# A hybrid attention and recurrence layer: the moving sums formed on GpSimd early on and kept in DRAM

**Profile.** One profiled execution on the slowest core, in us unless ns is written; L12 is line 12 of the kernel. 1 busy time (PEld: TensorE's weight loads), 2 busy tenths in 40 slices (PEclk: granted clock), 3 DMA queues, 4 the chain that ended last, 5 costly groups with the idle time before them and its releaser, 6 DMA issues.

```text
span 1034.9 us, 12973 instructions
## 1 busy us (share of the span) xinstructions
PE 1010.9 (98%) x4642; PEld 837.1 (81%) x4642; DVE 674.8 (65%) x777; ACT 473.3 (46%) x694; POOL 616.4 (60%) x374
## 2 busy tenths in 40 slices
PE   8999999999999999999979999999999999999996
PEld 6888888888888888877867788787887878888885
DVE  5745665104655654757887787878778488839755
ACT  4155445212555456475738476574846741102022
POOL 4653434457344433544488999999999734385223
PEclk9999999999999999999999999999999999999999
DMA  8143334565524211435452534435243788937012
GB/s 328 61 144 115 126 104 147 181 225 172 171 80 143 82 49 44 146 119 214 146 162 89 153 92 143 124 121 157 88 138 88 240 294 324 337 103 285 1 61 102
DMA packets 64629, 152.59 MB, mean 147 GB/s; under 512 B 6848, under 2 KB 7232, under 8 KB 64448
## 3 DMA queue, kind: packets, MB, share of 16 engines
q1 hardware_dynamic: 55936, 129.78, 37.9%
q10 hardware_dynamic: 8640, 22.11, 5.5%
HBM read 110.98 MB, written 40.89 MB: 147 GB/s over the span
## 4 chain that ended last, share of the span: by engine, by line
PE 82%; DVE 6%; POOL 6%; issue 3%; ACT 2%; DMA 1%; SPq 0%; DVEq 0%; ACTq 0%; POOLq 0%
PE proj L828 13%; PE proj L830 13%; PE proj L829 13%; PE proj L1015 6%; PE proj L1021 5%; PE proj L1019 5%; POOL w_lo L727 4%; PE aux L828 3%; PE aux L830 3%; PE aux L829 3%; PE aux L892 3%; PE aux L874 2%; PE proj L1130 1%; PE proj L1129 1%; PE aux L1130 1%
## 5 line engine op out<-in xcount | busy, mean ns | idle before, releaser
L692 POOL TENSOR_SCALAR w_hi<-raw 128x1024 fp32r<-128x1024 f32 (+1 forms) x46 | 60.8, 1323 | 256.2 <-PE proj L828 202.1
L828 PE MATMUL proj<-xt_hi,w_hi 128*128 128x512 f32 x480 | 193.8, 404 | 1.6 <-DVE xt_lo L1542 1.5
L830 PE MATMUL proj<-xt_hi,w_lo 128*128 128x512 f32 x480 | 187.9, 392 | 0.0
L829 PE MATMUL proj<-xt_lo,w_hi 128*128 128x512 f32 x480 | 187.8, 391 | 0.0
L727 POOL TENSOR_TENSOR w_lo<-raw,w_hi 128x512 fp32r<-128x512 f32 x66 | 126.4, 1919 | 4.4
L695 POOL TENSOR_TENSOR w_lo<-raw,w_hi 128x1024 fp32r<-128x1024 f32 (+1 forms) x46 | 124.4, 2705 | 3.8
L830 PEld LDWEIGHTS proj<-xt_hi,w_lo 128*128 128x128 f32 x480 | 90.1, 188 | 19.8
L828 PEld LDWEIGHTS proj<-xt_hi,w_hi 128*128 128x128 f32 x480 | 90.3, 188 | 17.8 <-DVE xt_lo L1542 2.4
L829 PEld LDWEIGHTS proj<-xt_lo,w_hi 128*128 128x128 f32 x480 | 90.4, 188 | 14.1
L1015 PE MATMUL proj<-xt_hi,w_hi 128*128 128x512 f32 x224 | 87.9, 392 | 1.5 <-POOL w_lo L727 1.5
L1021 PE MATMUL proj<-xt_hi,w_lo 128*128 128x512 f32 x224 | 87.3, 390 | 0.0
(11 more groups left out here) (193 smaller groups left out, 2462.6 us busy)
## 6 DMA issues: line engine op xcount, KB each, us to landing
raw<-stream SPq DMA_DIRECT2D x52, 512.0 KB, 4.2
presum_a<-stream SPq DMA_DIRECT2D x42, 256.0 KB, 2.9
sums<-presum_a SPq DMA_DIRECT2D x42, 256.0 KB, 2.0
raw<-sums SPq DMA_DIRECT2D x38, 256.0 KB, 2.7
spill<-part ACTq DMA_DIRECT2D x16, 512.0 KB, 2.8
merges<-stage_out ACTq DMA_DIRECT2D x32, 256.0 KB, 3.4
raw<-stream SPq DMA_DIRECT2D x31, 256.0 KB, 2.7
raw_half<-stream SPq DMA_DIRECT2D x21, 256.0 KB, 2.8
```

The costliest lines, as they stand in the source:

```text
L692: nc.gpsimd.tensor_scalar(hi, raw[:, raw_slot, cols], 1.0, 0.0, ALU.mult, ALU.add)\
L828: begun = nc.tensor.matmul(bank, wh, mov_hi, start=first, stop=False)
L829: nc.tensor.matmul(bank, wh, mov_lo, start=False, stop=False)
L830: return begun, nc.tensor.matmul(bank, wl, mov_hi, start=False, stop=last)
```

**Old kernel.**

| | before |
|---|---|
| median of three runs | 1034.65 us (1034.17 to 1036.53) |
| the profiled execution's own time | 1036.68 us |
| its span in the profile | 1034.9 us |
| PE busy | 1010.9 us (98%) |
| DVE busy | 674.8 us (65%) |
| POOL busy | 616.4 us (60%) |
| ACT busy | 473.3 us (46%) |
| mean granted TensorE clock | 0.996 |
| chain that ended last | PE 82%, DVE 6%, POOL 6%, issue 3%, ACT 2%, DMA 1% |

**Task.**

```python
proj = einsum('bsd,de->bse', x, w_in) + b_in
q, k, v, g_attn, x_rnn, g_rnn, m_attn, m_rnn = split(proj)
attn = window_attention(rope(q), rope(k), v, sink) * silu(g_attn)
xc = centred_depthwise_conv(x_rnn)                       # width 4
rnn = bidirectional_rglru(xc) * silu(g_rnn)              # a forward and a backward scan
merged = sigmoid(m_attn) * (attn @ w_branch_attn) + sigmoid(m_rnn) * (rnn @ w_branch_rnn)
x = layernorm(alpha * x + merged @ w_out + b_out) * gain + shift
```

**Change tried.** GpSimd forms t1 to t4 in place in the first load of x, one pair of k-slices after each split of the weight units 2 to 5. SyncE stores the eight slices to a DRAM tensor `moving`. The sums of weights start two units later (6 instead of 4). From block 1 on t1, t2 and t4 are loaded from `moving` straight into what becomes their low part, in six pieces of half a quarter, t3 in two; ScalarE copies to the high part, VectorE subtracts in place. The buffer of the second x, its loads and VectorE's sums are gone, and with them the wait of the `raw_half` loads for `t_split`. The second product of the first pair waits for four pieces, the fourth for six. In block 2 the recurrence's `scan_input` stands before the low parts of t3.

```diff
 N_SLOTS = 6
-FIRST_PRESUM = 4
+FIRST_PRESUM, FIRST_T = 6, 2
 BY_ACT = tuple(7 * q + i for q in MERGES[:-1] for i in (4, 5, 6))
...
             padded = allot(stage, "padded", [P, SEQ + HOLE])
-            with ExitStack() as build:
-                x_again = allot(build, "x_again", [P, 2, 2, SEQ])
             early = allot(stage, "early", [P, 3, HALF])
...
                     load(u, u % 2, u * UNIT)
+                if FIRST_T < u <= FIRST_T + KT // 2:
+                    k = u - 1 - FIRST_T
+                    sp.wait_ge(t_made, 4 * (k + 1))
+                    for j in (k, k + KT // 2):
+                        sp.dma_start(moving[:, j, :], x_raw[:, j, :]).then_inc(t_stored, 16)
                 for q, part in PRESUMS[u - 1]:
...
                 load(UNITS[name], UNITS[name] % 2, *COLS[name])
-            def load_again(k):
-                if k < 2:
-                    for i in range(2):
-                        sp.wait_ge(spilled[i], 16 * (1 + 4 * N_GROUPS))
-                else:
-                    sp.wait_ge(t_split, k - 1)
-                for j in range(2):
-                    sp.dma_start(x_again[:, k % 2, j, :], x_t[:, k + j * KT // 2, :])\
-                        .then_inc(x_again_landed[k % 2], 16)
+            def load_t(step):
+
+                t, c = t_steps[step]
+                if step == 0:
+                    sp.wait_ge(attn_split, 2 * N_HEADS + 2)
+                    sp.wait_ge(t_stored, 16 * KT)
+                if t == 1 and c == 0:
+                    sp.wait_ge(filled[branch_bank(1, 3)], FILLS["branch", 1, 3] + 1)
+                home, k, cols = t_home[t]
+                ks = slice(2 * c, 2 * c + 2)
+                sp.dma_start(home[3][:, ks, :], moving[:, k + 2 * c:k + 2 * c + 2, cols]).then_inc(t_landed[step], 16)
             for name in NAMES_B[:10]:
                 load_unit(name)
-            load_again(0)
-            load_again(1)
+            for step in range(6):
+                load_t(step)
             for name in NAMES_B[10:]:
                 load_unit(name)
-            load_again(2)
-            load_again(3)
+
+            def raw_half_free():
+                for i in range(2):
+                    sp.wait_ge(spilled[i], 16 * (1 + KT // 2 * N_GROUPS))
             def load_half(n):
...
                 if n < N_SLOTS:
-                    sp.wait_ge(*((unit_split, UNITS["x", 4] + 3) if slot < 4 else (t_split, KT // 2)))
+                    if slot < 4:
+                        sp.wait_ge(unit_split, UNITS["x", 4] + 3)
+                    else:
+                        raw_half_free()
                 else:
...
                 if b == PLAIN:
-                    sp.wait_ge(t_split, KT // 2)
+                    raw_half_free()
                 else:
...
                     sp.wait_ge(filled[0], FILLS["x", PLAIN + 1] + 1)
-                for dst, k in ((t3[3], 2 * c), (t3[2], 2 * c + KT // 2)):
-                    sp.dma_start(dst[:, ks, :], x_t[:, k:k + 2, second_half]).then_inc(t3_landed[c], 16)
+                sp.dma_start(t3[3][:, ks, :], moving[:, ks, second_half]).then_inc(t3_landed[c], 16)
             for i in range(3):
...
                         gate_weights_half(gates_of)
+            def moving_sums(k):
+
+                if k == 0:
+                    pool.wait_ge(x_split, KT)
+                x0, x1 = x_raw[:, k, :], x_raw[:, k + KT // 2, :]
+                nc.gpsimd.tensor_tensor(x0[:, first_half], x0[:, second_half], x0[:, first_half], ALU.subtract)\
+                    .then_inc(t_made, 1)
+                pool.wait_ge(t_made, 4 * k + 1)
+                nc.gpsimd.tensor_tensor(x0[:, second_half], x1[:, second_half], x0[:, second_half], ALU.subtract)\
+                    .then_inc(t_made, 1)
+                pool.wait_ge(t_made, 4 * k + 2)
+                nc.gpsimd.tensor_tensor(x1[:, second_half], x1[:, second_half], x0[:, first_half], ALU.subtract)\
+                    .then_inc(t_made, 1)
+                pool.wait_ge(t_made, 4 * k + 3)
+                nc.gpsimd.tensor_tensor(x1[:, first_half], x1[:, first_half], x1[:, second_half], ALU.subtract)\
+                    .then_inc(t_made, 1)
+
             for n in range(2):
...
                 ring(u, u, u % 2, u % 2)
+                if FIRST_T <= u < FIRST_T + KT // 2:
+                    moving_sums(u - FIRST_T)
                 for q, part in PRESUMS[u]:
...
                         pe.wait_ge(freed[0], FILL_P[0] + 1)
-                        pe.wait_ge(t_split, KT // 2)
+                        pe.wait_ge(t_split, 4)
                     product(q, i, c, t1, True)
...
                     pe.wait_ge(early_done, 4 * q + 1)
+                    if q == 0:
+                        pe.wait_ge(t_split, 6)
                     product(q, i, a, t2, False)
...
             def attention_hi(g, h, half):
+                if g == 0:
+                    act.wait_ge(t_stored, 16 * KT)
                 act.wait_ge(attn_gated, h * 2 + (g * 2 * HEADS + half + 3))
...
                 act.dma_start(states[:, b * SEQ:(b + 1) * SEQ], square[:, :]).then_inc(state_stored, 16)
-            def t_high(k):
-                for i, (src, dst) in enumerate(((x_again[:, k % 2, 0, first_half], t1_hi),
-                                                (x_again[:, k % 2, 1, second_half], t2_hi),
-                                                (x_again[:, k % 2, 1, first_half], t4_hi))):
-                    act.wait_ge(t_summed, 3 * k + i + 1)
-                    copy(dst[:, k, :], src).then_inc(t_hi_done, 1)
+            def t_high(step):
+                t, c = t_steps[step]
+                ks = slice(2 * c, 2 * c + 2)
+                act.wait_ge(t_landed[step], 16)
+                copy(t_home[t][0][0][:, ks, :], t_home[t][0][3][:, ks, :]).then_inc(t_hi_done, 1)
             def t3_high(c):
-                act.wait_ge(t3_step, c + 1)
+                act.wait_ge(t3_landed[c], 16)
                 ks = slice(2 * c, 2 * c + 2)
...
                 if b == 2:
-                    t_high(2)
+                    t_high(3)
                 if not last_one:
...
                 if b == 2:
-                    t_high(3)
+                    t_high(4)
+                    t_high(5)
                 if last_one:
...
                     t_high(1)
+                    t_high(2)
                 if m is None:
...
                 if m is not None:
+                    if b == 2:
+                        t3_high(0)
                     early_copy(m, 1)
...
                     if b == 2:
-                        t3_high(0)
+                        t3_high(1)
                     high_weights(m, 6)
-                    if b == 2:
-                        t3_high(1)
                     early_copy(m, 2)
...
                 tt(square[:, :], state[0][:, :], silu_g[:, :], ALU.mult).then_inc(rnn_done, 1)
-            def t_sums(k):
-
-                dve.wait_ge(x_again_landed[k % 2], 32 * (k // 2 + 1))
-                x0, x1 = x_again[:, k % 2, 0, :], x_again[:, k % 2, 1, :]
-                tt(x0[:, first_half], x0[:, second_half], x0[:, first_half], ALU.subtract).then_inc(t_summed, 1)
-                dve.wait_ge(t_summed, 3 * k + 1)
-                tt(x1[:, second_half], x1[:, second_half], x0[:, first_half], ALU.subtract).then_inc(t_summed, 1)
-                dve.wait_ge(t_summed, 3 * k + 2)
-                tt(x1[:, first_half], x1[:, first_half], x1[:, second_half], ALU.subtract).then_inc(t_summed, 1)
-
-            def t_low(k):
-
-                x0, x1 = x_again[:, k % 2, 0, :], x_again[:, k % 2, 1, :]
-                for i, (src, (hi, lo, _, _)) in enumerate(((x0[:, first_half], t1), (x1[:, second_half], t2),
-                                                     (x1[:, first_half], t4))):
-                    dve.wait_ge(t_hi_done, 3 * k + i + 1)
-                    last = tt(lo[:, k, :], src, hi[:, k, :].bitcast(f32), ALU.subtract)
-                last.then_inc(t_split, 1)
-
-            def t3_sums(c):
-
+            def t_low(step):
+
+                t, c = t_steps[step]
+                hi, lo, _, plain = t_home[t][0]
                 ks = slice(2 * c, 2 * c + 2)
-                dve.wait_ge(t3_landed[c], 32)
-                tt(t3[3][:, ks, :], t3[2][:, ks, :], t3[3][:, ks, :], ALU.subtract).then_inc(t3_step, 1)
+                dve.wait_ge(t_hi_done, step + 1)
+                tt(lo[:, ks, :], plain[:, ks, :], hi[:, ks, :].bitcast(f32), ALU.subtract).then_inc(t_split, 1)
             def t3_low(c):
...
                         dve.wait_ge(merge_stored[at_out], 32 * d + 16 * (number // 2))
+                    if d == 0 and number < 2:
+                        for i in range(2):
+                            dve.wait_ge(spilled[i], 16 * (1 + KT // 2 * N_GROUPS))
                     if d and number < 2:
...
                     twin_sum(m, 0)
-                if b == 2:
-                    t_sums(2)
                 if not last_one:
...
                 if b == 2:
-                    t_low(2)
```

(21 more changed lines are left out.)

**Outcome.** About level: a run takes 0.47% more time than it did.

The changed kernel takes 1039.81 us (median of four runs, 1039.43 to 1040.3) against 1034.66 us before: ratio 1.0047, 95% interval 1.0035 to 1.0059. It is 5.2 us slower.

The account below looks back on a forecast made before the run. TensorE was taken to bound the kernel nearly everywhere, so only its gaps could be won: 6.5 us of gaps plus 1 us of clock less 0.7 us of new waits, 6.8 us, giving 1027.8 us, range 1024.5 to 1032.5.

Parts of the forecast that it names:

- the price of the sixteen early sums: From 30 to 110 us: sixteen GpSimd subtractions, 20.6 us, should fit between the weight splits; nothing charged in the forecast.
- The way to the other side: Early sums collide with VectorE's softmax steps and delay weight splits; TensorE loses 10 us, ending near 1038 us; slower: 0.10.
- The gain: From 515 to 560 us: earlier scan inputs win TensorE's gaps and some clock, 6.8 us in all after new waits.
- gaps from 515 to 560 us: TensorE is busy 37.97 of 45 us there; 6.5 of the 7.0 us of gaps counted as won.
- 1 us of clock: From 515 to 560 us the mean granted clock is 0.96, costing up to 1.8 us; 1 us counted as won.
- new waits on pieces of t: Waits that the change adds for pieces of t: 0.7 us taken off the gain.
- The scan inputs: VectorE's inputs to the recurrence's scans, at 526.42 us before, need only the roots and should start some 10 us sooner.

Follow-up runs that it names:

- the early half: Only GpSimd's moving sums, their stores to DRAM and the weight sums starting at unit 6, added to the kernel before: 1044.48 us, ratio 1.0096.

**Why the prediction was wrong.**

**The main cause.** The kernel is 5.2 us slower because GpSimd's early sums, and the weight splits that they push back, hold up VectorE's chain of small instructions for the decay constants, which stands ahead of the first q rotation. Nine of these take 8.71 us in place of 1.89, the rotation starts 9.5 us late, TensorE stands 6.0 us waiting for its result and then runs at a granted clock of 0.50 from 58.8 to 64.4 us. With the chain moved behind the first attention group, and nothing else changed, the kernel took 1030.96 us in place of 1039.81; the same move in the kernel before changed nothing (1035.03 beside 1034.79 us).

**The step that failed** is the price of the sixteen early sums. The prediction put it at nothing in its sum, because GpSimd was idle 38 of the 80 us from 30 to 110 while TensorE never stopped, so that the sums should fit between the splits. They do fit on GpSimd, and in that stretch the profile shows no wait of TensorE for a weight split. But they cost 9.7 us: with the sums and their stores alone added, the kernel before took 1044.48 us. The idle time of the engine that takes on work says nothing of an engine that it holds up. VectorE had 2.42 us of slack between the constants and the rotation, and the constants ended 11.9 us later (51.23 us in place of 39.35). The order of time in the kernel before shows that slack, and it shows a hold of the same kind:

```profile
33.27 2.36 DVE L1710 TENSOR_SCALAR norm_scratch<-nrate 128x20 f32<-128x20 f32 x1
...
32.36 3.24 POOL L695 TENSOR_TENSOR w_lo<-raw,w_hi 128x1024 fp32r<-128x1024 f32 x1
```

The chain's first instruction, of a size that takes 0.18 us in the rest of the chain, took 2.36 us there and ended (35.63 us) with a weight split on GpSimd (35.60). The rest of the chain ran while GpSimd was idle.

**The way to the other side was named, at 10 us, but for another victim.** The prediction feared a meeting of the sums with the softmax steps and late weight splits, ending near 1038 us, and gave slower one chance in ten. That its 10 us lie so near the 9.7 us that the early half costs is luck, since these came through the constants. With the constants moved, the meeting with the softmax steps is still there and costs next to nothing: 1030.96 us with the sums, 1030.31 us in the run that left the subtractions out (and the constants in place). A masking step of the softmax (128x384, one operand in PSUM) took 0.62 us both amid a subtraction and with GpSimd idle. One chance in ten was low for a risk whose price, as the prediction itself put it, exceeded the whole gain.

**The gain was right in its mechanism and too large in its size.** Forecast: 6.8 us, that is 6.5 of 7.0 us of gaps from 515 to 560 us and 1 us of clock, less 0.7 us for new waits on pieces of t. The late half of the change alone (the loads from DRAM and the moved steps, with x itself stored in place of the sums) gave 4.5 us (interval 2.9 to 6.4, from the ratio 0.9938 to 0.9972). The scan inputs did start 11.8 us sooner, where some 10 were forecast, and no new wait for a piece of t showed. But the gaps were read from one profiled execution of 1036.68 us, 2.0 us above the median of 1034.65; another, of the kernel before with only the constants moved, at 1034.35 us, has 3.9 us of gaps there and a clock of 1.00. Of 3.9 us the late half leaves 1.6 us; over the wider stretch from 460 to 600 us it leaves 2.1 of 5.7 us. Where the last 0.9 us of the 4.5 come from stays open. The table showed the profiled execution's own time, and its distance to the median was a sign that its gaps might be larger than the usual ones.

**The rest is additive.** 1034.79 + 9.7 - 4.5 = 1040.0 us, against 1039.81 measured.

**What to carry to other kernels.**

Before work goes to an idle GpSimd, read what VectorE does in the same stretch, and whether it runs there because GpSimd is idle: a chain of small dependent instructions suffered most here, since each may be held for the rest of a GpSimd instruction, however little it has to do. Move such a chain away if nothing needs it yet, or cut the GpSimd work into shorter instructions; either brought this change from 5.2 us slower to about 3 to 4 us faster. And take gaps for a sum from an execution whose time is the median's.

**What the runs showed of the hardware.**

A VectorE instruction with two inputs in SBUF is held until the running GpSimd instruction ends, not slowed in proportion: 128x20 instructions of 0.18 us took 1.16 us behind subtractions of 1.3 us, and 0.38 us (median) behind pieces of 0.46 us. Not every instruction is held: the rotation's first step, which reads one operand from PSUM, took 1.28 us with and without sums beside it, and the softmax's reciprocal, with a single input of 128x1, took 0.17 us amid a subtraction (69.07 us in the changed kernel, the subtraction from 68.83 to 70.11) and 0.16 us with GpSimd idle. The Trainium skill, page "SBUF — State Buffer", section "Who interferes with whom", says that VectorE and GpSimd share one pair of ports, that it is a lock for a whole instruction, and that a VectorE instruction with two SBUF inputs contends with a GpSimd instruction that reads SBUF, while one with a single SBUF input, outside the two-port modes, does not. The trace agrees, by the lengths just given. The same section of the Trainium skill lists `tensor_scalar` among the instructions that can enter a two-port mode and so contend; here it was held as well (`rate`, 1.22 us in place of 0.18). It works the other way too: GpSimd subtractions of 1.3 us took 2.16 and 2.27 us at 31.40 and 33.64 us, beside VectorE's k rotation and low part.

The stall had a second price: after 6.0 us without work TensorE's matmuls started 0.43 us apart until 64.4 us, in place of 0.23, with the granted clock at 0.50 from 58.8 to 64.4 us, which is the lower of its two levels, 1.2 GHz.
